# Attention's softmax denominators: sums in tiles of their own, and two groups of products a job instead of five

### Which function is being tuned?

```python
def block_attention(q, k, v):      # q (B, Lq, 8 heads, 128), k/v (B, Lk, 2 heads, 128)
    ...
        s = jnp.einsum('bqkgd,bskd->bkgqs', qblk.astype(jnp.float32), kf) * scale
        p = jax.nn.softmax(s, axis=-1)
        return jnp.einsum('bkgqs,bskd->bqkgd', p, vf).astype(q.dtype)
...
        k_all = jnp.concatenate([cache_k[:, j].astype(k_l.dtype), k_l], axis=1)   # 512 + 2048 keys
        y_lat = block_attention(q_l, k_all, v_all) @ attn_w_o[j]
```

### What does the change do?

The sum of two chunks' exponentials no longer overwrites the second ring tile; it goes to one of 8 tiles of 1024 bf16 columns. For S0 these lie in the upper half of the residual-stream buffer `h0` (columns from byte 16384), for S1 at the start of `ra`. The denominators' products of a job run in two groups, after chunks 9 and 19, with five sums each, instead of after 3, 7, 11, 15 and 19 with two each. The output projection of S0 puts its second half into the lower half of `h0` instead of `ra`. `A` gives the keys of `h0` in the form that the residual stream uses, (name, chunk, half).

```diff
@@ def A(name, lo, hi):
+            if name[0] == "h":
+                return [(name, b // 2, b % 2) for b in range(lo // 2048, (hi + 2047) // 2048)]
             return [(name, b) for b in range(lo // 1024, (hi + 1023) // 1024)]
@@ values(I), odd chunks
-                    P.dve(lambda e: e.tensor_tensor(out=I.pt, in0=s, in1=I.pt, op=ALU.add), 512, sk + I.pk, I.pk, sh=True)
-                    J.sums.append((I.pt, I.pk, c))
+                    cnt["sum"] = (cnt["sum"] + 1) % 8
+                    o = s0 + cnt["sum"] * 2048
+                    t, tk = st[:, o // 2:o // 2 + 1024], A(sn, o, o + 2048)
+                    P.dve(lambda e: e.tensor_tensor(out=t, in0=s, in1=I.pt, op=ALU.add), 512, sk + I.pk, tk, sh=True)
+                    J.sums.append((t, tk, c))
@@ denominators(J)
-                nb, J.sums = J.sums[:2], J.sums[2:]
+                nb, J.sums = J.sums[:5], J.sums[5:]
@@ loop over the chunks
-                for lag, cs, fn in ((5, (3, 7, 11, 15, 19), denominators), (6, (19,), recip), (10, (19,), norm_o)):
+                for lag, cs, fn in ((5, (9, 19), denominators), (6, (19,), recip), (10, (19,), norm_o)):
@@ calls
-        g = attend(S0, UU, [(yb_t, "yb", 12288)])
+        g = attend(S0, UU, [(yb_t, "yb", 12288)], (h_t[0].bitcast(BF16), "h0", 16384))
-        g = attend(S1, UE, [(raf, "ra", 36864), (raf, "ra", 40960)])
+        g = attend(S1, UE, [(raf, "ra", 36864), (raf, "ra", 40960)], (ra_t, "ra", 0))
-        run(wo_out(S0, UU, [(yb_t, "yb", 0), (raf, "ra", 0)]))
+        run(wo_out(S0, UU, [(yb_t, "yb", 0), (h_t[0], "h0", 0)]))
```

More of the change, by code:

```diff
@@ L948, in load_tab @@
                 P.dma("sp", tab[:, a, :], rope[a, :, U.ui * 1024:U.ui * 1024 + 1024], 128 * 4096, writes=TA[a])
-        cnt = {"pt": 0, "set": 0, "o": 0, "rc": 0}
+        cnt = {"pt": 0, "set": 0, "o": 0, "rc": 0, "sum": 0}
         rcp_t = yb_t[:, 3072:4096]
@@ L985, in attend_p, with attend @@
                     yield
-        def attend(U, qbuf, osbs):
+        def attend(U, qbuf, osbs, sums):
             ob, nk, npt = 4, 20, 8
+            st, sn, s0 = sums
             pt0 = WR - 2 * npt
```

### Where does the old version spend its time?

How to read it: one execution, slowest core, us unless ns; L and a number is a source line. 1 busy time by engine, 2 the same in 40 slices (tenths; PEclk the granted TensorE clock), 3 DMA queues, 4 the chain that set the end, 5 groups by cost and what they waited for, 6 DMA issues and landing times.

```text
span 2531.3 us, 37635 instructions; the slowest of 8 cores (2514.1 to 2531.3 us)
## 1 busy us (share of the span) xinstructions
PE 2382.3 (94%) x12993; PEld 1089.1 (43%) x12993; DVE 1571.8 (62%) x1747; ACT 1347.7 (53%) x1849; POOL 1196.1 (47%) x1106
## 2 busy tenths in 40 slices
PE   1898999999999999999889999999999999999998
PEld 0343444444444444444444333333444444444446
DVE  0556586666366727772795788397497637746752
ACT  1333443544347525443787888799654435534433
POOL 1147462854466648455464234320354455546434
PEclk9999999999999999999999999999999999999999
DMA  9456846365376644644425400100355465439621
GB/s 183 97 105 126 174 83 121 56 106 96 69 154 131 133 81 85 117 83 89 76 39 104 145 11 13 30 1 1 67 87 89 71 131 123 106 69 180 112 50 68
DMA packets 75226, 231.93 MB, mean 92 GB/s; under 512 B 9248, under 2 KB 14880, under 8 KB 75040
## 3 DMA queue, kind: packets, MB, share of 16 engines
q0 software_dynamic: 48512, 170.55, 40.0%
q1 hardware_dynamic: 26528, 58.98, 7.2%
HBM read 370.65 MB, written 29.36 MB: 158 GB/s over the span
## 4 chain that ended last, share of the span: by engine, by line
PE 78%; DMA 6%; DVE 4%; issue 4%; ACT 4%; POOL 2%; another core or an unknown queue 1%; SPq 0%; DVEq 0%; ACTq 0%; POOLq 0%
PE ps L668 38%; PE ps L601 22%; PE ps L1022 6%; PE ps L1032 5%; PE ps L872 3%; DMA h<-x_in 2%; DMA wr<-win 2%; DVE ra L700 1%; POOL rs L487 1%; PE ps L1049 1%; PE ps L493 1%; ACT yb L101 1%; PE ps L932 1%; DMA h<-h_mem 1%
## 5 line engine op out<-in xcount | busy, mean ns | idle before, releaser
L668 PE MATMUL ps<-u,wr 128*128 128x512 bf16 x5328 | 1187.8, 382 | 25.2 <-DMA wr<-win 15.9
L668 PEld LDWEIGHTS ps<-u,wr 128*128 128x128 bf16 x5328 | 513.8, 98 | 640.1 <-issue 48.2
L700 DVE SCALAR_TENSOR_TENSOR ev<-ps,par,ev 128x1023 f32<-128x1023 f32 (+1 forms) x336 | 428.5, 1281 | 165.8 <-ACT ev L101 134.2
L601 PE MATMUL ps<-ra,wr 128*128 128x512 bf16 (+1 forms) x2338 | 508.9, 378 | 11.8 <-ACT sqb L101 3.7
L101 ACT ACTIVATE wr<-ps 128x1024 bf16<-128x1024 f32 (+1 forms) x352 | 329.3, 984 | 46.9 <-PE ps L1022 45.9
L601 PEld LDWEIGHTS ps<-ra,wr 128*128 128x128 bf16 x2338 | 227.5, 98 | 287.0 <-issue 21.0
L101 ACT ACTIVATE ev<-ps,par 128x1024 f32<-128x1024 f32 x168 | 186.6, 1111 | 225.0 <-PE ps L668 221.6
L700 DVE SCALAR_TENSOR_TENSOR ra<-ps,par,ra 128x1023 f32<-128x1023 f32 (+1 forms) x192 | 243.3, 1278 | 37.3 <-ACT ra L101 25.4
L786 POOL TENSOR_TENSOR ra<-ev 128x1023 bf16<-128x1023 f32 (+1 forms) x84 | 199.2, 2371 | 141.9 <-ACT ev L101 68.5
L487 POOL TENSOR_TENSOR rs<-rs,sqb 128x512 f32<-128x512 f32 (+1 forms) x125 | 183.3, 1475 | 123.9 <-ACT sqb L101 122.5
L1032 PE MATMUL ps<-wr,ra 128*128 128x512 bf16 x640 | 193.3, 381 | 4.9 <-DVE ra L1059 2.6
(11 more groups left out here) (182 smaller groups left out, 2702.0 us busy)
## 6 DMA issues: line engine op xcount, KB each, us to landing
wr<-wup POOLq DMA_DIRECT2D x132, 512.0 KB, 6.3
wr<-wdn POOLq DMA_DIRECT2D x41, 704.0 KB, 6.5
wr<-modw POOLq DMA_DIRECT2D x40, 512.0 KB, 7.0
wr<-win POOLq DMA_DIRECT2D x24, 768.0 KB, 9.9
h_mem<-h SPq DMA_DIRECT2D x24, 512.0 KB, 7.4
h<-h_mem SPq DMA_DIRECT2D x24, 512.0 KB, 5.5
h_out<-h SPq DMA_DIRECT2D x40, 256.0 KB, 6.2
h<-x_in SPq DMA_DIRECT2D x16, 512.0 KB, 10.8
```

The lines of the kernel that those rows point to most:

```text
L601: ins = e.matmul(bank(b, n), w3[:, k, :], rhs(k), start=(k == 0), stop=(k == nk - 1))
L668: ins = e.matmul(bank(b + ct), lhs_fn(kc), ub.ap[:, kc, ct * 512:ct * 512 + 512], start=(kc == 0), stop=(kc == KC - 1))
L700: P.dve(lambda e, ro=ro, zi=zi, w=w: e.scalar_tensor_tensor(out=ro, in0=zi, scalar=w, in1=ro, op0=ALU.mult, op1=ALU.add), 1024, rd + wr, w ...
```

### How long did it take before?

| | before |
|---|---|
| time, median of 3 runs | 2530.21 us (2528.87 to 2577.18) |
| profiled execution: span of the slowest core | 2531.3 us (other cores from 2514.1) |
| TensorE busy, 1460 to 1520 / 1700 to 1760 us | 58.59 / 58.79 of 60 us |
| ScalarE busy, 1460 to 1520 / 1700 to 1760 us | 50.44 / 55.62 of 60 us |
| VectorE busy, 1460 to 1520 / 1700 to 1760 us | 50.85 / 50.66 of 60 us |
| denominators' matmuls (L1049) | 640, from 1365.5 to 1785.9 us |
| pairwise sums (L1040) | 160, median 692 ns; TensorE waited 2.7 us for them, 2 times |
| granted TensorE clock from 1340 to 1760 us | 0.97 to 1.00 |
| stores of the residual stream to memory (h_mem<-h), 1300 to 1700 us | 8, median 6.5 us to landing, the last issued at 1412.1 |

### Did it help?

Run time stayed within half a per cent, down by 0.24%.

The changed kernel is faster by a quarter of a per cent: the ratio of its runs to those of the kernel before is 0.9976, 95% interval 0.9967 to 0.9984, which is 6.1 us less of 2530. Its median is 2528.7 us (lowest 2524.76), that of the kernel before, in the same set of runs, 2538.4 us (lowest 2528.87); both medians hold runs in which cores ran at a lower clock, so the ratio is the number to go by. The profiled executions show none of it, since their slowest cores end alike: the span after is 2531.1 us, on core 7, that before 2531.3 us, on core 0, while the cores of one kernel differ by 17 to 19 us.

A forecast was written before the change was run, and what follows sets the result against it. TensorE was taken as the limit in the attention's first two thirds, ScalarE nearly so in the last jobs. The sum was 2530 - 6 (turns) - 1 (last jobs) + 1 (start) = 2524 us, range 2512 to 2536.

The forecast's parts named there:

- 6 us from turns of TensorE into the 32-column form: Woven first two thirds of S0's and S1's attention, TensorE the limit: 27 turns saved at 0.22 us, 6 us gain.
- 1 us in the last jobs: Last attention jobs, ScalarE nearly the limit: fewer waits for denominators' groups, counted as 1 us gain in all.
- 1 us for the start of S0's attention: First sums wait until the prompt unit's old residual is finished and stored; exponentials and projections fill most; 1 us loss.
- The price of a turn: TensorE, denominators' group of two sums: 0.43 us, of which 0.21 columns and 0.22 the turn into and out of 32-column form.
- its own waits: ScalarE per last job: two long groups make it wait 2 x 0.55 = 1.1 us, five short ones 5 x 0.23 = 1.15.
- The rival of the forecast: Start of S0's attention: exponentials stand still until stores land, TensorE dry for 14 us, 2538 us; no separate chance given.

### Why the total agreed by luck and the parts of the prediction did not

Forecast was 2524 us, 6 us less than 2530: 6 us from turns of TensorE into the 32-column form in the stretches that TensorE limits, 1 us in the last jobs, less 1 us for the start of S0's attention. By the ratio 6.1 us less were measured (0.9976, interval 0.9967 to 0.9984). The near equality is luck: the largest term did not come in most of the place where it was counted, and a term that the sum did not hold stood in for it. The parts, in us, counted matmul by matmul, medians of the six cores with complete records. A job runs from its first scores to those of the next, the last one to S1's last values products; S0 and S1 are the two halves of a sample, PU the prompts:

| kernel | S0, first job | S0, jobs 2 to 8 | S1, first four jobs | S1, last four | end, to the next feed-forward |
|---|---|---|---|---|---|
| before | 39.2 | 180.7 | 117.0 | 87.7 | 34.3 |
| changed | 40.7 | 180.3 | 113.0 | 88.5 | 30.1 |
| tiles of their own, five groups | 44.4 | 182.3 | 116.4 | 88.0 | 32.0 |
| tiles of their own, nine groups | 45.4 | 183.6 | 116.0 | 88.2 | 29.4 |
| before, half of the exponentials | 36.8 | 178.2 | 111.4 | 85.6 | 34.7 |
| changed, half of the exponentials | 41.4 | 170.0 | 108.2 | 92.0 | 30.2 |

**The main cause.** Fewer groups gained some 10.6 us, and the sums' tiles of their own cost 4.6. With the tiles of their own but still five groups of two sums the kernel was at 1.0018 of the time before (1.0007 to 1.0029); with two groups of five it was at 0.9976. The gain of 10.6 is not 48 turns paid at 0.22 us each, though the product is the same. By the table 3.7 of it lie in S0's first job, where a wait of 2.7 us for the first denominators and the slower clock behind it went, 2.0 in S0's other jobs, 3.4 in S1's first four, 1.9 in the end, and the last four jobs grew by 0.5.

**The step that failed: 6 us for 27 turns, each counted in full because TensorE was busy 98% of the time.** Nearly all of these turns, three in each of nine jobs, are those of S0's eight jobs (TensorE was less busy at their two ends, 86% from 1360 to 1380 us and 87% from 1560 to 1580, on core 0). In S0's jobs 2 to 8 the forecast put 21 turns at 4.6 us; before and after differ by 0.4 us. Taken apart, the tiles of their own cost 1.6 us there and the 21 turns gave back 2.0, 0.1 us each; 28 more turns (nine groups against five) cost 1.3, under 0.05 each. TensorE was not the only limit. With half of the exponentials left out, the same seven jobs took 10.3 us less in the changed kernel and 2.5 less in the kernel before, and there the change gained 8.2 us where with all of them it gained 0.4. So the exponentials take up time in these jobs that the saved turns would have freed. The waits agree. In these jobs on core 0 TensorE did not wait for exponentials before, and some 2.9 us after; for VectorE's copies of the products it waited 2.1 us before and 4.3 after. The other way, the denominators waited 2.7 us for sums before and 0.5 after, so that the 0.4 us of gain need not be turns at all. From the list of waits (us in total, times, longest), first of the kernel before, 1396.4 to 1577.2 us, then of the changed one, 1396.4 to 1576.7:

```profile
PE ps L1049 <- DVE wr L1040: 2.7, 2, 2.3
PE ps L1032 <- DVE yb L1059: 2.1, 6, 0.8
```

```profile
PE ps L1035 <- DVE yb L1065: 4.3, 14, 1.4
PE ps L1025 <- ACT wr L101: 2.2, 9, 0.5
PE ps L1035 <- ACT wr L101: 0.7, 2, 0.4
PE ps L1055 <- DVE h L1046: 0.5, 1, 0.5
```

As 8.2 us are more than 21 turns are worth, the order of the work counts too, and no run parts the two. The 98% misled because a matmul of 512 columns shows as 0.38 us busy while its successor can start after 0.213, and gaps below their difference do not show as idle.

**The price of a turn** was right. A group of one, two and five sums cost TensorE 0.32, 0.43 and 0.76 us: 0.21 us for the turn and 0.11 for a sum, where 0.22 and 0.107 were estimated. That changing the form drains TensorE stands in the Trainium skill, TensorEngine Tiling (Array Packing), Key Properties; the traces agree with it as far as a cost shows, and put the number to it.

**The start** was put at 1 us. In the changed kernel S0's first job took 1.5 us more than before, so that size was near. Alone, the tiles cost 5.2 us there (39.2 to 44.4), and two groups took 3.7 of them back. The tiles lie where the prompt unit's residual is kept. VectorE therefore did that residual first for the upper chunks, the first sum ran some 5 us later than before, and with five groups TensorE waited 2.7 us for the first denominators. That the old content must be stored first was seen; that the late sums meet the first group, and that the later group avoids it, was not. With the first job alone put back as before the first 20 us were healed, but three stores then went out around the load of the value projection's weights. These landed after 9.3 us instead of 5.2, TensorE waited 4.7 us for them, the granted clock was 0.83 over the 20 us around that wait, and the kernel took 1.0024 of the time before. That issuing engines share the same DMA engines and their transfers interleave is stated by the Trainium skill, DMA: Bandwidth & Descriptors, Issuing engines are not separate DMA queues; this run, with two different issuing engines and the late landing, agrees.

**The end was not in the sum at all.** From S1's last values products to the next feed-forward it took 34.5 us before and 30.3 after, 4.2 us, more than half of the measured gain. Before, TensorE waited for the output projection's weights on all eight cores, 0.4 to 2.8 us, after on one. On the slowest core it waited 2.2 us, and with the lower clock afterwards (0.91 over 40 us against 1.00) 92 matmuls took 22.4 us where at 0.213 us each they need 19.6. That a wait for a transfer is followed by a slow stretch agrees with the Trainium skill, TensorE: Matmul & The Clock Gate, HAM oscillation. What removes the wait is only partly settled: the end took 32.3 us with tiles of their own and five groups, about 29.4 with nine groups, and 30.0 to 30.3 in the three kernels whose S1 has two groups and all of its exponentials. It hangs on when the weights are asked for and land against the last products, not on the number of groups alone.

**S1's attention** gained 3.3 us, 4.0 in its first four jobs less 0.8 in the last four. The forecast had 0.7 us of turns there and 1 us in the last jobs; that 1 us did not follow from its own waits either, 1.1 against 1.15 us a job.

**S0's part was worth nothing.** With S0's attention left as before and only S1's changed, the stretch took 452.7 us against 453.0 with both changed and 459.3 before, and the kernel 0.9983 of the time (0.9971 to 0.9995). The rival of the forecast, a standstill of 14 us at the start and 2538 us, did not come about; a smaller loss of the kind did, 1.5 us in the first job.

Left open: why 32 more turns cost S1's attention nothing while 24 fewer gain 2.9 us there. The order of all engines differs between these kernels, and no run separates the turn from the order.

### What carries over to other kernels?

Price a move of intermediate results into a borrowed buffer by what must leave that buffer first: the finishing and the storing of the old content jump ahead of other work, and the stores may then meet a weight load. Where a program's order is computed from dependencies, a change of buffers is also a change of order, so measure it alone, apart from the saving that it makes possible. A TensorE that reads 98% busy with matmuls shown longer than their spacing may still lose a tenth of its time, so the share does not show that TensorE alone sets the pace; sum the columns and compare them with the time that passed, and relieve the other engine in a trial run before counting a saving in full. When a total agrees, check its parts by stretch before believing the reasons.

### What did the runs show of the hardware?

- A group of concurrent 32-column matmuls between full-width ones costs 0.21 us, whatever it holds, and 0.11 us for each four matmuls of 256 columns (0.32, 0.43, 0.76 us for one, two, five sums).
- Around a wait of 4.67 us for weights the granted clock was 0.83 over 20 us. After the waits before the output projection, 2.23 us the last of them, it was 0.91 over 40 us, and 92 matmuls took 22.4 us instead of 19.6. In the kernel before, where TensorE waited for these weights on all cores, it was 0.91 on three, 0.96 on four and 1.00 on the one that waited least (0.4 us); in the changed kernel 1.00 on six and 0.96 on two. A wait of 1.64 us in the kernel with five groups left it at 1.00 on core 0.
- A load of 512 KB of weights landed after 9.3 us with three stores of 512 KB issued within 1.5 us of it, and after 5.2 us without (core 3).
- In S0's attention TensorE was busy 58.59 of 60 us while its lost time grew by about 2 us in 20 (from 11.0 us at 80 to 22.4 at 200 in the kernel before), 9 to 10%.
